# Conditioning chunks of 2048 columns in one PSUM bank, and no conditioning work in the mixers

**Profiler page.** The page is one execution under the profiler, slowest core; times in us unless marked ns, Lnnn a source line. Parts: engine busy times, 40 slices in busy tenths (PEclk is TensorE's granted clock), DMA queues, the critical chain, the costliest instruction groups (busy, mean ns, idle before and its releaser), DMA issues.

```text
span 1426.6 us, 23507 instructions
## 1 busy us (share of the span) xinstructions
PE 1350.7 (95%) x10218; PEld 1264.4 (89%) x10218; DVE 694.2 (49%) x740; ACT 561.3 (39%) x712; POOL 87.0 (6%) x93
## 2 busy tenths in 40 slices
PE   5999999999979899999989999999997889999997
PEld 3899999979858599999969999997996579999997
DVE  3443343358773544444454444435677454444433
ACT  4433242354334633333353333335342355333331
POOL 0000000000620000000000000000035100000000
PEclk8999999999979999999999999999997899999998
DMA  9756656474526644446373444638445132444440
GB/s 371 260 186 213 217 194 251 161 275 148 207 95 230 234 143 152 148 169 250 115 291 119 151 148 165 246 147 299 159 148 210 49 117 79 159 147 147 166 159 37
DMA packets 50377, 255.49 MB, mean 179 GB/s; under 512 B 7023, under 2 KB 12015, under 8 KB 30063
## 3 DMA queue, kind: packets, MB, share of 16 engines
q1 hardware_dynamic: 50110, 253.08, 49.0%
q0 software_dynamic: 176, 1.09, 0.2%
HBM read 249.26 MB, written 4.89 MB: 178 GB/s over the span
## 4 chain that ended last, share of the span: by engine, by line
PE 82%; ACT 5%; DVE 5%; DMA 3%; issue 2%; POOL 2%; SPq 2%; DVEq 0%; ACTq 0%; POOLq 0%
PE PS L492 25%; PE PS L493 25%; PE PS L494 24%; PE PS L501 2%; PE PS L547 2%; ACT hmh L979 1%; ACT sq L979 1%; DMA z<-in_ada 1%; DMA stage<-in_ada_w 1%; DVE raw L1464 1%; POOL y L1728 1%; DVE sq L1468 1%; POOL z L1721 1%; DMA raw<-in_w_in 1%; PE PS L739 0%
## 5 line engine op out<-in xcount | busy, mean ns | idle before, releaser
L492 PE MATMUL PS<-hmh,WHI 128*128 128x320 f32 x1856 | 580.4, 313 | 12.4 <-DVE hml L1276 11.3
L493 PE MATMUL PS<-hml,WHI 128*128 128x320 f32 x1856 | 574.2, 309 | 0.0
L494 PE MATMUL PS<-hmh,WLO 128*128 128x320 f32 x1856 | 573.9, 309 | 0.0
L1228 DVE TENSOR_TENSOR WLO<-raw,WHI 128x2048 fp32r<-128x2048 f32 (+1 forms) x148 | 366.2, 2474 | 404.9 <-ACT WHI L947 404.9
L947 ACT ACTIVATE WHI<-raw 128x2048 fp32r<-128x2048 f32 (+1 forms) x148 | 303.8, 2053 | 346.4 <-PE PS L494 340.5
L492 PEld LDWEIGHTS PS<-hmh,WHI 128*128 128x128 f32 x1856 | 350.7, 189 | 23.6 <-issue 12.8
L493 PEld LDWEIGHTS PS<-hml,WHI 128*128 128x128 f32 x1856 | 350.9, 189 | 0.2
L494 PEld LDWEIGHTS PS<-hmh,WLO 128*128 128x128 f32 x1856 | 350.7, 189 | 0.0
L492 PE MATMUL PS<-hhl,WHI 128*128 128x320 f32 x704 | 216.8, 308 | 0.0
L494 PE MATMUL PS<-hhl,WLO 128*128 128x320 f32 x704 | 216.7, 308 | 0.0
L493 PE MATMUL PS<-hhl,WHI 128*128 128x320 f32 x704 | 216.7, 308 | 0.0
(11 more groups left out here) (235 smaller groups left out, 903.7 us busy)
## 6 DMA issues: line engine op xcount, KB each, us to landing
raw<-in_w_in SPq DMA_DIRECT2D x88, 1024.0 KB, 4.8
raw<-in_w_out SPq DMA_DIRECT2D x32, 1408.0 KB, 6.0
stage<-in_ada_w SPq DMA_DIRECT2D x78, 512.0 KB, 6.9
ada<-in_ada_w SPq DMA_DIRECT2D x50, 512.0 KB, 6.4
raw<-in_m_in SPq DMA_DIRECT2D x20, 1024.0 KB, 4.8
raw<-in_m_out SPq DMA_DIRECT2D x8, 1024.0 KB, 6.2
z<-in_ada SPq DMA_DIRECT2D x3, 1024.0 KB, 12.5
big<-in_ada SPq DMA_DIRECT2D x2, 1024.0 KB, 18.9
```

What stands on the lines that cost most here:

```text
L492: mm(out, hi, rhi, start=first, stop=False)
L493: mm(out, hi, rlo, start=False, stop=False)
L494: return mm(out, lo, rhi, start=False, stop=last)
L1228: tt(WLO[:, slot, 0:width], raw[:, slot, 0:width], WHI[:, slot, 0:width].bitcast(F32), ALU.subtract).then_inc(s_lo[slot], 1)
```

**Timings so far.**

| what | value |
|---|---|
| time, median of 3 runs | 1430.54 us (1430.48 to 1432.27) |
| the profiled execution: its time, its span | 1428.37 us, 1426.6 us |
| mean granted clock of TensorE | 0.971 |
| TensorE matmul busy | 1350.7 us (95%) |
| VectorE, ScalarE, GpSimd busy | 694.2 us, 561.3 us, 87.0 us |
| HBM read | 249.26 MB, mean 178 GB/s |
| pieces (line 501): matmul records from `stage`, from `ada` | 624 and 400, 16 a piece |

**Task.**

```python
mod = (jax.nn.silu(c) @ a_w + a_b).reshape(B, N_SUB, 3, D_MODEL)[:, :, :, None, :]

def modulate(y, i):
    return rms_norm(y, g_pre[i]) * (1.0 + mod[:, i, 1]) + mod[:, i, 0]

def residual(y, out, i, w):
    return y + w * mod[:, i, 2] * rms_norm(out, g_post[i])

x = residual(x, swiglu(modulate(x, 0), f_in[0], f_out[0]), 0, FFN_RES_WEIGHT)
mix, new_k, new_v, S_new, conv_new = mixer(modulate(x, 1), pos0, kv_prev, S0, conv_prev, lb,
                                            m_in, m_out, sinks, gnorm, cw)
x = residual(x, mix, 1, 1.0)
x = residual(x, swiglu(modulate(x, 2), f_in[1], f_out[1]), 2, FFN_RES_WEIGHT)
```

**Patch.** A chunk is now 2048 columns, 512 for each of the four column groups, and fills a PSUM bank (6 and 7 by turns). There are 8 chunks of 8 pieces; a piece is one k-tile by 2048 columns, still 1 MB: 4 matmuls of 512 columns. Each chunk lies whole in one stage: two in the first FFN's input stage (16 pieces), one in each of four gaps (5 before the statistics, 3 behind), one in the input stage of each of the next two FFNs (a piece in each of the iterations 0 to 7), none in the mixers. The copy, the transposes (four instead of two) and the bias come once per chunk, for two old chunks together. The second load of the mixer's output weights waits for another event, as the pieces between are gone.

```diff
-PIECES = 4
+PIECES = 8
 CHUNKS = 9
-FFN_GAP = ["S0", "S1", "ada", "B0", "B1", "B2", "C0", "C1", "C2", "ada"]
-MIX_GAP = ["ada", "M"] * 3
-OUT_GAP = ["P0", "P1", "P2", "P3", "ada", "S0", "S1", "P0", "P1", "ada"]
-N_FIRST = 12
-HOMES = ["ada", "C0"] + ["ada"] * (N_FIRST - 2) + FFN_GAP + MIX_GAP + OUT_GAP + FFN_GAP + FFN_GAP + MIX_GAP
-AT_GAP, AT_MIX, AT_OUT = {0: 12, 2: 38, 3: 48}, (22, 58), 28
-BANKS = [6, 7, 6, 4, 6, 7, 6, 7, 6, 4, 6, 7, 4, 6, 7, 6]
+FIRST = [[2, 3], [4, 5], [6, 7], [8, 9], [10], [11], [12], [13], [14], [15]]
+FIRST_HOMES = ["ada", "C0", "ada", "C1", "ada", "C2", "ada", "C0", "ada", "C1"] + ["ada"] * 6
+FFN_GAP = ["S0", "S1", "ada", "B0", "B1", "B2", "C0", "C1"]
+OUT_GAP = ["P0", "P1", "P2", "P3", "ada", "S0", "S1", "P0"]
+HOMES = FIRST_HOMES + FFN_GAP + OUT_GAP + ["ada"] * 8 + FFN_GAP + ["ada"] * 8 + FFN_GAP
+AT_GAP, AT_OUT, AT_FFN = {0: 16, 2: 40, 3: 56}, 24, {2: 32, 3: 48}
...
-            def columns(u, bank, halves):
-
-                for i in (0, 1):
-                    k = 2 * (u % PIECES) + i
-                    for j in range(4):
-                        last = mm(PS[32 * j:32 * j + 32, bank, 0:256], cT[:, k, :],
-                                  halves[i][:, j * 256:(j + 1) * 256], start=(k == 0), stop=(k == KT - 1))
+            def partial(p):
+
+                c, k = p // PIECES, p % PIECES
+                if k == 0 and c > 1:
+                    pe.wait_ge(s_mod, 2 * c - 1)
+                pe.wait_ge(s_ada[p % LANDS], 32 * (p // LANDS + 1))
+                halves = home(p)
+                for j in range(4):
+                    last = mm(PS[32 * j:32 * j + 32, 6 + c % 2, :], cT[:, k, :],
+                              halves[j // 2][:, (j % 2) * 512:(j % 2) * 512 + 512], start=(k == 0), stop=(k == KT - 1))
                 last.then_inc(s_part, 1)
...
-                done = {2: (7, 8), 3: (9, 10, 11), 5: ()}[n]
-                body(0, None, None, n)
-                for it in range(1, 6):
-                    body(it, done[it // 2] if it % 2 and it // 2 < len(done) else None)
+                if n in AT_FFN:
+                    done = {2: (3, 4), 3: (5, 6)}[n]
+                    for it in range(IT_IN):
+                        body(it, {1: done[0], 9: done[1]}.get(it), (AT_FFN[n] + it,) if it < 8 else (),
+                             n if it == 0 else None)
+                    return
+                body(0, None, (), n)
                 hold(pe)
-                with pe.Fori(6, IT_IN) as it:
+                with pe.Fori(1, IT_IN) as it:
                     body(it)
...
-                if p is None:
-                    y_stats(n, 5)
-                    if n < 3 * DEPTH - 1:
-                        x_stats(n + 1)
-                    return
                 y_stats(n, 5)
-                for i in range(7):
-                    partial(p + i)
-                x_stats(n + 1)
-                for i in range(7, 10):
-                    partial(p + i)
+                if p is not None:
+                    for i in range(5):
+                        partial(p + i)
+                if n < 3 * DEPTH - 1:
+                    x_stats(n + 1)
+                if p is not None:
+                    for i in range(5, 8):
+                        partial(p + i)
...
             def mixer(l):
 
-                p = AT_MIX[l]
-                partial(p)
...
-                        if n % 2 == 0:
-                            partial(p + n // 2)
...
-                        if n == 5:
-                            turned(chunk_of(3 * l + 1, 2))
...
-                partial(p + 4)
...
-                partial(p + 5)
...
                 out_weights(0)
-                piece(AT_MIX[l])
-                sp.wait_ge(s_used[1], l * ITS + OFF_MI + IT_MI + 1)
-                for p in range(AT_MIX[l] + 1, AT_MIX[l] + 6):
-                    piece(p)
-                    if p == AT_MIX[l] + 3:
-                        out_weights(1)
+                sp.wait_ge(ev["sc"], 2 * (l + 1))
+                out_weights(1)
```

More of the change, by code:

```diff
@@ L50 @@
 ITS = OFF_F1O + IT_OUT
-PIECES = 4
+PIECES = 8
 CHUNKS = 9
-FFN_GAP = ["S0", "S1", "ada", "B0", "B1", "B2", "C0", "C1", "C2", "ada"]
-MIX_GAP = ["ada", "M"] * 3
-OUT_GAP = ["P0", "P1", "P2", "P3", "ada", "S0", "S1", "P0", "P1", "ada"]
-N_FIRST = 12
-HOMES = ["ada", "C0"] + ["ada"] * (N_FIRST - 2) + FFN_GAP + MIX_GAP + OUT_GAP + FFN_GAP + FFN_GAP + MIX_GAP
-AT_GAP, AT_MIX, AT_OUT = {0: 12, 2: 38, 3: 48}, (22, 58), 28
-BANKS = [6, 7, 6, 4, 6, 7, 6, 7, 6, 4, 6, 7, 4, 6, 7, 6]
+FIRST = [[2, 3], [4, 5], [6, 7], [8, 9], [10], [11], [12], [13], [14], [15]]
[4 more added lines that the diff above has]
+AT_GAP, AT_OUT, AT_FFN = {0: 16, 2: 40, 3: 56}, 24, {2: 32, 3: 48}
+AHEAD = 5
 LANDS = 16
 HHL0, Z0, BIG0 = 5120, 5120, 14656
-STAGE = {"S0": (0, 1024), "S1": (2048, 3072), "M": (0, 2560),
+STAGE = {"S0": (0, 1024), "S1": (2048, 3072),
          "B0": (HHL0, HHL0 + 1024), "B1": (HHL0 + 2048, HHL0 + 3072), "B2": (HHL0 + 4096, HHL0 + 5120),
@@ L178, in trunk @@
         cT = sb("cT", [P, KT, 32])
-        adp = sb("adp", [P, 256])
+        adp = sb("adp", [P, 512])
         mod = [sb(f"mod{g}", [P, 24, NS]) for g in "ABC"]
@@ L244, in trunk @@
         rset = cst[:, C_RS:C_RS + T]
-        adps = [adp[:, :], yf[:, 2048:2304]]
+        adps = [adp[:, 0:256], yf[:, 2048:2304]]
         def chunk_of(n, j):
@@ L394, in ffn_in @@
                     sp.wait_ge(s_p0, 8)
-                    piece(1)
+                    for p in (1, 3, 5, 2):
+                        piece(p)
                     for it in range(2, IT_IN):
-                        piece(it)
                         both(it)
-                    piece(N_FIRST - 1)
+                        for p in {2: (7, 4, 9), 3: (6,), 4: (8,)}.get(it, (it + 5,)):
+                            piece(p)
                 else:
@@ L403, in ffn_in @@
                         sp.wait_ge(s_used[1], l * ITS + OFF_MO + IT_MO + 1)
-                        for p in range(AT_OUT + 5, AT_OUT + 10):
+                        for p in range(AT_OUT + 5, AT_OUT + len(OUT_GAP)):
                             piece(p)
@@ L407, in ffn_in @@
                         free_ffn((l - 1) * ITS + OFF_F1O + IT_OUT - 1, AT_GAP[2])
+                    ahead = 8 if n in AT_FFN else 0
+                    for it in range(1, ahead + 1):
+                        piece(AT_FFN[n] + it - 1)
+                        both(it)
                     hold(sp)
-                    with sp.Fori(1, IT_IN) as it:
+                    with sp.Fori(ahead + 1, IT_IN) as it:
                         both(it)
@@ L417, in free_ffn @@
                 sp.wait_ge(s_used[1], last + 2)
-                for p in range(p0 + 6, p0 + 10):
+                for p in range(p0 + 6, p0 + 8):
                     piece(p)
@@ L437, in _ @@
                         free_ffn(l * ITS + OFF_F0O + IT_OUT - 1, AT_GAP[3 * l])
-                        sp.wait_ge(s_part, AT_GAP[3 * l] + 10)
+                        sp.wait_ge(s_part, AT_GAP[3 * l] + 9)
                         sp.dma_start(kc[:, :, 0:WIN], A["k"][l]).then_inc(s_cache, 16)
@@ L494, in mm3, with turned @@
                 return mm(out, lo, rhi, start=False, stop=last)
-            def columns(u, bank, halves):
-                for i in (0, 1):
-                    k = 2 * (u % PIECES) + i
-                    for j in range(4):
-                        last = mm(PS[32 * j:32 * j + 32, bank, 0:256], cT[:, k, :],
-                                  halves[i][:, j * 256:(j + 1) * 256], start=(k == 0), stop=(k == KT - 1))
-                last.then_inc(s_part, 1)
[L505 to L513, removed]
+            def partial(p):
[7 more added lines that the diff above has]
+                              halves[j // 2][:, (j % 2) * 512:(j % 2) * 512 + 512], start=(k == 0), stop=(k == KT - 1))
+                last.then_inc(s_part, 1)
+            def turned(c):
                 pe.wait_ge(s_adp, c + 2)
-                for i in (0, 1):
-                    last = nc.tensor.transpose(PS[:, BANKS[c], i * P:(i + 1) * P], adp[:, i * P:(i + 1) * P], ident)
+                for i in range(4):
+                    last = nc.tensor.transpose(PS[:, 6 + c % 2, i * P:(i + 1) * P], adp[:, i * P:(i + 1) * P], ident)
                 last.then_inc(s_adt, 1)
@@ L558, in ffn_in, with body @@
                 n = 3 * l + 2 * f
-                def body(it, done=None, p=None, norm=None):
+                def body(it, done=None, pieces=(), norm=None):
                     g = l * ITS + off + it
@@ L566, in body @@
                         turned(done)
-                    if p is not None:
+                    for p in pieces:
                         partial(p)
@@ L574, in ffn_in @@
                     partial(0)
+                    partial(1)
                     for it in range(1, IT_IN):
[L576 to L579, removed]
+                        body(it, 0 if it == AHEAD else None, FIRST[it - 1])
+                    turned(1)
                     return
```

(56 more changed lines are left out.)

**Forecast.** The prediction took TensorE to bound the places that the change fills. Its terms, +20 for pieces, -1 for shorter ones, -9 for gaps, -1 and +2 in the mixers, gave +11 us: 1441 us, range 1434 to 1448.

**Effect.** Run time went up by 0.94%.

The changed kernel takes 1441.56 us (median of 8 runs, 1434.66 to 1443.26) against 1430.16 us for the kernel before (8 runs, 1419.22 to 1433.66). The ratio is 1.0094, 95% interval 1.0068 to 1.0120: slower by 0.9%, with the whole interval above 1. The profiled execution took 1442.3 us, its span is 1440.4 us, 13.8 us more than the span before. Mean granted clock of TensorE: 0.959, before 0.971.

What follows compares the result with a forecast made beforehand.

Steps and rivals of the forecast that it cites:

- twenty pieces: Saturated FFN input stages: four more pieces in the first, eight in each of two others, +20 us.
- shorter gaps: Four gaps between sub-layers: each ends 1.5 to 3 us earlier with fewer pieces ahead of the statistics, -9 us for four.
- twelve pieces: Mixers of the kernel before: TensorE waits there for the other engines, so their twelve pieces cost nothing.
- a lone piece with switching: FFN input stages: one piece standing alone between matmuls costs 0.9 to 1.1 us, switching included.
- shorter ones in the first stage: First FFN input stage: shorter pieces return about 1 us.
- five pieces would end after about 4.5 us: Start of each gap: five pieces end just when the first squares are ready; seven hold the statistics until 6.2 to 6.5 us.
- the wait for the seventh piece's transfer: Gaps: where the seventh piece waits for its transfer, the statistics are held 1.17 us longer.
- fewer copies: Mixers: fewer copies and turns save about 1 us.
- a lower clock: Mixers: a colder TensorE, whose granted clock already falls, costs 1 or 2 us.
- +20 - 1 - 9 - 1 + 2 = +11: Whole kernel, us: twenty pieces, shorter pieces in the first stage, four gaps, fewer copies in the mixers, colder TensorE there.
- the mixers' and their output stages' share: Mixers: -1 us for fewer copies and turns, +2 for a colder TensorE; no separate term for output stages.

**Why the prediction was right.**

The prediction said 1441 us, in a range of 1434 to 1448; 1441.56 was measured, against 1430.16 before. The mechanism held: the move puts twenty pieces (the units of 1 MB in which the conditioning weights are multiplied) where TensorE is saturated, and shorter gaps give part of it back. That the number was met within 1 us is luck: single terms were off by up to some 4 us, and the errors mostly cancelled.

**The main cause: pieces of the conditioning product were moved from where TensorE waits to where it never does.** In the mixers TensorE waits for the other engines, and twelve pieces cost nothing in them: the two took 152.8 us together with the pieces and 152.8 without. The FFN input stages keep TensorE busy for their whole length. With the matmuls of the sixteen pieces in the second and third FFN left out, and their loads kept, the kernel took 1422.87 us, 18.7 less than the changed one; so the matmuls there are the loss, and the loads are not. With six of them put back into the first mixer, in the new format, the stretch with the FFN fell from 260.0 to 253.5 us, the one with the mixer stayed (184.7 and 184.1 us), and the kernel took 1436.12 us; so the place decides. The mixer was not wholly free to these wider pieces: one came onto its chain of waits with 1.86 us, which a higher clock behind it made good. The old format in the new places was not run; that the format costs nothing rests on a piece's equal time in both.

**The pieces' price in the FFN stages was mis-sized.** The prediction took 0.9 to 1.1 us for a lone piece with switching, +20 us for twenty of them, and 1 us back from shorter ones in the first stage. A lone piece costs 1.20 us, by the changed kernel's timeline: 1.00 itself, and 0.20 for the steps into and out of it. The Trainium skill, in "TensorEngine Tiling (Array Packing)", section "Tiling Modes", says that a change of tiling mode drains TensorE. The trace fits that, in that the steps into and behind a piece are 0.23 and 0.26 us and not 0.15; a drain as such is not seen in it. The first three FFNs, input and output stage together, grew by 3.6, 10.0 and 9.6 us, 23.2 in all: eight lone pieces make 9.6, and the second FFN also has four more transposes, some 0.1 us each. The first FFN's four additional pieces cost 0.9 us each, because ten pieces stand there in pairs now (two before), and a pair takes 1.85 us and pays the steps once. So the 1 us that was expected back there came, and from the pairs; the wider matmuls gave nothing: a lone piece takes 1.00 us with 8 records as with 16, and in a row one takes 0.886 us (five in 4.43) as before 0.883 (seven in 6.18).

**The gaps gave back a little less than forecast.** In a gap between two sub-layers the statistics of the next norm (sums of squared activations) wait behind the pieces that stand ahead of them, now five and not seven. Nine us were predicted for four gaps, 7.4 measured (1.4, 1.4, 2.4, 2.2). That five pieces would end after about 4.5 us, when the first of these squares are ready, was right (4.43), and so was the wait for the seventh piece's transfer, which made the last two gains the larger ones. With seven pieces put back ahead of the statistics, the stretches of two gaps grew by 1.5 and 1.4 us. In the third gap, a colder TensorE took part of the gain (its granted clock 0.92, and 1.00 before).

**The mixers came out even.** The prediction took 1 us off for fewer copies and added 1 to 2 for a lower clock. The first mixer went from 75.3 to 77.5 us and the second from 77.5 to 75.3, while the mean granted clock fell in both (0.89 and 0.83 to 0.76). What changed places is one group of matmuls on the chain: before, it took 5.6 us in the first mixer (clock 0.72) and 7.1 in the second (0.50), after the change 7.1 (0.50) and 5.0 (0.84); the rest of a mixer took 69.7 and 70.4 us before, 70.4 and 70.3 after. With matmuls of no use put into both mixers the mean clock rose to 0.84, and the kernel took 1442.21 us: the lower clock there is not the loss. Their output stages took 1.4 us less, which the forecast did not have. Most of it is the clock as well: the statistics at the end of the first one took 2.50 us before, at the lower level (0.50) after a wait of 3.32 us, and 1.35 us after the change, at the higher level (1.00) after a wait of 1.48 us.

So 23.2 for the pieces, less 7.4 in the gaps, 1.4 in the output stages and 1.0 at the start, with 0.5 at the end, makes 13.9, against 13.8 us between the two profiled spans. The 1.0 is chance: in the five kernels that share the changed start, the first piece begins at 51.9 to 55.7 us, and at 53.4 in the kernel before. Forecast was +20 - 1 - 9 - 1 + 2 = +11, and the medians differ by 11.4: a piece's price was too low by a fifth, the gaps' return too high, the mixers' and their output stages' share too dear by 2.4, and single executions of either kernel spread over 9 to 14 us, so that the nearness of 11 and 11.4 is no proof of the sum.

**What to carry to other kernels.**

Price a move of work by where the engine stands when it gets there: a piece cost 1.2 us between matmuls of a saturated stage, and twelve cost nothing in two stages in which the engine waits for others. Before taking filler work out of such a stage for the sake of tidy units, look in the chain of waits for it; if it is not there, nothing is gained by taking it out. Fewer and wider instructions gave nothing here, where the time per piece was the same to 0.01 us.

**What was not expected of the hardware.**

The mean granted clock changes from one execution to the next, and the time goes with it. The kernel before took 1419.59 us in a run at a mean clock of 0.979 and 1433.53 us at 0.966; the changed one 1434.66 us at 0.969 and 1443.26 us at 0.959. Where in the kernel it differs can be seen in the profiled executions alone. Even within one execution the two mixers differ. In the changed kernel's chain, the pair of matmul groups that takes 0.62 and 0.41 us in the first mixer takes 0.36 and 0.26 at the same place in the second. The stretches of these groups in the first and in the second mixer, and one behind the third gap (same columns as above):

```profile
404.70:410.40 5.70, 5.70 (x34) 4.43 (x32) 4.11 (x5) 0.00 (x0) 0.00 (x0) 0.50 0.88 354
1108.80:1112.00 3.20, 3.20 (x35) 2.52 (x35) 3.17 (x6) 0.00 (x0) 0.00 (x0) 1.00 0.82 287
750.20:753.40 3.20, 3.14 (x10) 2.74 (x11) 2.77 (x7) 3.20 (x9) 0.00 (x0) 0.51 0.01 5
```

The granted clock is at its lower level (0.50, 1.2 GHz) in the first and at its higher one (1.00, 2.4 GHz) in the second: 2.5 us for the same work.

Behind the third gap the clock fell to 0.51 (the last of these rows) although TensorE had not been idle for long: after waits of 1.33 and 0.46 us the matmuls take 0.47 us each from 750.66 on, and 0.31 again some 3 us later. In the kernel before, TensorE waited 0.33, 0.46 and 0.84 us at the same place, and the clock stayed at its higher level (1.00). In the fourth gap of the changed kernel, in the same execution, waits of 1.27, 0.46 and 0.85 us left it there too. So these waits alone do not say why it fell, and that stays open.
